# Feature jobs of an input projection: 512 columns and 4 k tiles a group instead of 256 and 8, and the middle adaLN row sums from group 14 on

## The chip, the cores and the metric

The kernel runs on one core of one Trainium2 chip. The metric is the device time of one execution in microseconds (us). Each of the core's engines works off its own list of instructions in order and waits on semaphores: PE multiplies matrices, DVE and ACT work on rows of 128 partitions, POOL fills memory here, and SP issues the DMAs that bring weights from memory.

## The reference, cut to what matters

One layer of a streaming encoder on 256 tokens of width 2048, all in float32.

```
mod = c @ w_ada + b_ada                          # 2048 x 12288
sh1, sc1, gt1, sh2, sc2, gt2 = split(mod, 6)
h = rmsnorm(x, g_mix) * (1 + sc1) + sh1
proj = h @ w_in                                  # 2048 x 5376
qa, ka, va, qr, kr, vr, gr = split(proj)
ya = sliding_window_attention(qa, ka, va, sinks) * beta_attn
yr = silu(gr) * head_group_norm(retention(qr, kr, vr), g_ret)
x = x + gt1 * (concat(ya, yr) @ w_out)
h2 = rmsnorm(x, g_ffn) * (1 + sc2) + sh2
x = x + gt2 * (square(relu(h2 @ w1)) @ w2)
out = rmsnorm(x, g_final)
```

## The kernel before, in words

Weights come in items of 1 MB (128 partitions x 2048 float32) through six slots of the buffer `stage`. An item is either a **group**, a piece of `w_in` or `w_out` that PE multiplies, or a **tile**, 128 rows of `w_ada` that DVE multiplies with `c` and adds to the row sums `acc` (line 960). The list `ITEMS` fixes the order of both: 16 tiles come before group 0, and `tiles_before(g)` (line 85) says how many come before group g. Tiles 16 to 31 complete the first modulation and 32 to 79 are the middle row sums, which begin at `SUM_FROM`. There are 58 groups before the MLP: groups 0 to 18 are the first half of the k tiles of `w_in`, 19 to 41 the second half, 42 to 57 `w_out`. `G_B` is 19 and `G_OA` is 42.

A group passes three engines. ACT rounds the weights to `w_hi` (line 440), DVE subtracts to get the rest `w_lo` (line 1013, called the split here), and PE adds up three products per tile: high by high, high by low, low by high. `w_hi` and `w_lo` have two halves each, so the rounding of group g waits until PE has finished group g - 2. In DVE's list the tiles that stand before group g come first, then the split of g, then whatever the loop at line 1169 puts behind it.

The projection is cut into **jobs**. A feature job (`feat`, line 713) computes 256 columns of `w_in`, transposed, in one group of 8 k tiles, and its result takes one PSUM bank. A token job (`tok`, line 736) computes 512 columns, 4 k tiles a group, and its result takes two banks. Two groups after a job's last one its result is taken out: in the first half by ACT (`keep_half`, line 483), in the second half by DVE (`take_out`, line 1153, behind the split).

The attention on 8 pairs of heads runs between the groups of the second half. `pair_at(g, step)` (line 266) says which pair is at which step in group g: scores on PE at step 1, logits on DVE at step 3 (line 1040), exponentials on ACT and sums on DVE at step 4, transposition on PE at step 5, product with the values on PE at step 6 (line 791), and at step 8 the result's high part on ACT (line 525) and low part on DVE (line 1074, `attention_tail`). A new pair starts every second group. PE waits for all 8 pairs (`att_ready`) between group 42 and the retention's products of queries and keys (line 803), and again before group 43. Group 42 itself waits for 4 pairs. After group 17 PE sums up the modulation, and DVE then modulates the second half of the activations (lines 999, 1019, 1025), for which group 19 waits.

Of the kernel before, what the change touches and what calls it, by code (L numbers as in the profile page):

```python
# [13 lines left out]
P = 128  # L14
D = 2048
T = 256
TT = T // P
KT = D // P
# [12 lines left out]
FEAT_COLS = 256  # L31
TOK_COLS = 512
# [3 lines left out]
Q0 = 0  # L36
KV0 = ATTN
QR0 = ATTN + 2 * KV_COLS
# [10 lines left out]
def w_in_jobs(k0, between):  # L49

    jobs = [("feat", KV0, k0, HALF)]
    jobs += [("feat", Q0 + FEAT_COLS * n, k0, HALF) for n in range(4)] + between
    jobs += [("feat", QR0 + FEAT_COLS * n, k0, HALF) for n in range(8)]
    jobs += [("tok", GR0 + TOK_COLS * n, k0, HALF) for n in range(2)]
    return jobs + [("tok", VR0, k0, HALF)]

# [2 lines left out]
JOBS += [("out_attn", TOK_COLS * n, 0, HALF) for n in range(STRIPS)]  # L59
JOBS += [("out_ret", TOK_COLS * n, HALF, HALF) for n in range(STRIPS)]  # L60
J_B = len(w_in_jobs(0, []))
J_BQ, J_BGR = J_B + 1, J_B + 14
J_OA = J_BGR + 3
J_OR = J_OA + STRIPS
J_MLP = J_OR + STRIPS
# [12 lines left out]

SH1, SC1, GT1, SH2, SC2, GT2 = (n * D for n in range(6))
MOD_UNITS = [(SH2, 0), (GT1, 1), (SC2, 0), (GT2, 1)]  # L80
SUM_FROM = 18
PRE = 5 * KT


def tiles_before(g):

    return KT + min(KT, (7 * g + 6) // 8) + min(3 * KT, max(0, (g - SUM_FROM) * 4 // 3))


ITEMS = [("tile", n) for n in range(KT)]  # L90
# [22 lines left out]
def build(nc, x, c, w_ada, b_ada, g_mix, w_in, beta_attn, sinks, g_ret, w_out, g_ffn, w1, w2,  # L113
          g_final, consts, decay_in, out):
    with ExitStack() as ctx:
# [114 lines left out]
        def group_source(j, q):  # L230

            kind, c0, k0, _ = JOBS[j]
            if kind == "feat":
                return w_in_v[:, k0:k0 + 8, c0:c0 + FEAT_COLS]
            w = w_in_v if kind == "tok" else w_out_v
            return w[:, k0 + 4 * q:k0 + 4 * q + 4, c0:c0 + TOK_COLS]

        def banks(j):
# [9 lines left out]
        def psum_of(j):  # L248

            b = banks(j)  # L250
            return ps_job[:, b[0], :].rearrange("p (k n) -> p k n", k=2) if len(b) == 1 else ps_job[:, b[0]:b[1] + 1, :]

        def result_of(j):

            kind, c0, _, _ = JOBS[j]
            if c0 == KV0:
                return k_dup[:, :, :]
            if c0 < KV0:
                return q_T[:, c0 // P:c0 // P + 2, :]
            if kind == "feat":  # L260
                return qk_ret[:, (c0 - QR0) // P:(c0 - QR0) // P + 2, :]
            if c0 < GR0:
                return v_ret[:, (c0 - VR0) // TOK_COLS, :, :]
            return gate[:, :, c0 - GR0:c0 - GR0 + TOK_COLS]

        def pair_at(g, step):

            b, odd = divmod(g - step - FIRST[J_BQ] - 1, 2)
            return b if not odd and 0 <= b < PAIRS else None

        block = ctx.enter_context(nc.Block())
# [406 lines left out]
        def _(pe):  # L678
# [34 lines left out]
            def half_feature_group(j, k0, ring):  # L713
# [7 lines left out]
                        last = nc.tensor.matmul(o, w_lo[:, ring, ws], act_hl[:, k0 + k, 0:T], start=False, stop=(k == 7))  # L721
                last.then_inc(group_used, 1)

            def feature_group(k0, ring, pair, last_group):

                for k in range(8):
                    kt = k0 + k
                    for e in range(2):
                        o = ps_job[:, 2 * pair + e, :]
                        ws = slice(k * FEAT_COLS + e * P, k * FEAT_COLS + (e + 1) * P)  # L730
                        nc.tensor.matmul(o, w_hi[:, ring, ws], act_hl[:, kt, :], start=(kt == 0), stop=False)  # L731
                        last = nc.tensor.matmul(o[:, T:2 * T], w_lo[:, ring, ws], act_hl[:, kt, 0:T], start=False,  # L732
                                                stop=last_group and k == 7)
                last.then_inc(group_used, 1)
# [25 lines left out]
                last.then_inc(kv_spread, 1)  # L760

            def scores(b):
                pe.wait_ge(evacuated, J_BQ + b // 2 + 1)
                if b:
                    pe.wait_ge(logits_ready, b)
                if b == SH2_PAIR:
# [64 lines left out]
            for j in range(J_MLP):  # L831
                kind, _, k0, _ = JOBS[j]
                for q in range(N_GROUPS[j]):
# [13 lines left out]
                        pe.wait_ge(ret_ready, 4 * q + 4)  # L847
                    if kind == "feat":
                        half_feature_group(j, k0, g % 2)
                    else:  # L850
                        token_group(act_hl, k0 + 4 * q, g % 2, j % 2, q == 0, q == N_GROUPS[j] - 1)
                    if g == G_B - 2:
# [523 lines left out]
```

## Time and profile before

| | us |
|---|---|
| median of 3 runs | 1222.36 (1220.56 to 1224.03) |
| profiled execution: its own time | 1223.27 |
| profiled execution: span from first to last instruction | 1221.5 |
| PE busy in the span | 1132.6 (93%) |
| DVE busy | 846.3 (69%) |
| ACT busy | 486.0 (40%) |

A row of the timeline gives the start and the duration in us, the engine, the line, the operation, what is written and read, the shapes, how many such instructions the row merges, and in brackets how long the engine was idle before and what ended that. Instructions overlap at their ends, so the step from one start to the next is the cost of an instruction in a chain of equal ones. Group 0 begins on PE at 68.9 us, group 19 at 188.48, group 42 at 356.08, and the last group before the MLP ends at 473.49.

### The profile page before, as it was taken

To read this page: it belongs to the slowest core of one execution; us is meant where nothing else is said; L and a number is where in the kernel's file an instruction comes from. 1 tells how busy PE (TensorE), PEld (TensorE's weight loads), DVE (VectorE), ACT (ScalarE), POOL (GpSimd) and SP (SyncE) were. 2 spreads that over 40 slices of the span, in tenths; PEclk is the share of its full clock that TensorE was granted. 3 is DMA by queue.
4 is the path that set the end of the run, shared out by engine and by line. 5 is a ranking of instruction groups with operands and counts; after the bars stand their busy time and mean duration, and the time that the engine had idled before them with its cause. 6 is when DMAs were issued, how large, how long until landed. Compare 5 with 4: busy or idle time off the path is not lost.

```text
span 1221.5 us, 15489 instructions
## 1 busy us (share of the span) xinstructions
PE 1132.6 (93%) x6163; PEld 974.9 (80%) x6163; DVE 846.3 (69%) x667; ACT 486.0 (40%) x492; POOL 22.4 (2%) x22
## 2 busy tenths in 40 slices
PE   0479999999999888999999999999999999999995
PEld 0479988799888767888888888888888888888884
DVE  5877779998998997775665555655555655555665
ACT  2233442554553334434333444333434333444341
POOL 2000000000000001000000000000000000000001
PEclk9779989999999898999999999999999999999998
DMA  9999979997897975466765657666666666655541
GB/s 364 397 314 333 361 273 335 336 348 290 325 368 287 340 255 195 140 221 221 259 241 180 193 179 264 218 239 182 195 191 239 224 239 182 190 177 201 178 172 69
DMA packets 165017, 302.67 MB, mean 248 GB/s; under 512 B 5104, under 2 KB 97904, under 8 KB 156400
## 3 DMA queue, kind: packets, MB, share of 16 engines
q1 hardware_dynamic: 164032, 299.65, 70.8%
q10 hardware_dynamic: 688, 2.40, 0.5%
q8 instruction: 29, 0.48, 0.2%
q14 instruction: 12, 0.10, 0.0%
q0 software_dynamic: 256, 0.05, 0.0%
HBM read 299.98 MB, written 2.10 MB: 247 GB/s over the span
## 4 chain that ended last, share of the span: by engine, by line
PE 79%; DVE 14%; issue 4%; DMA 2%; ACT 1%; ACTq 0%; DVEq 0%
PE ps_job L731 19%; PE ps_job L745 13%; PE ps_job L746 12%; PE ps_job L747 12%; PE ps_job L732 10%; DVE acc L960 4%; DVE w_lo L1013 4%; PE ps_job L719 3%; PE ps_job L721 3%; PE ps_job L720 3%; PE ps L705 1%; DMA stage<-in_w_ada 1%; ACT w_hi L440 1%; PE ps L695 1%; DMA cst<-in_consts 1%
## 5 line engine op out<-in xcount | busy, mean ns | idle before, releaser
L1013 DVE TENSOR_TENSOR w_lo<-stage,w_hi 128x2048 fp32r<-128x2048 f32 x186 | 426.1, 2291 | 248.7 <-ACT w_hi L440 248.6
L440 ACT ACTIVATE w_hi<-stage 128x2048 fp32r<-128x2048 f32 x186 | 356.3, 1916 | 529.1 <-PE ps_job L747 321.5
L731 PE MATMUL ps_job<-act_hl,w_hi 128*128 128x512 f32 x1024 | 361.9, 398 | 1.1 <-DVE w_lo L1013 1.1
L732 PE MATMUL ps_job<-act_hl,w_lo 128*128 128x256 f32 x1024 | 287.5, 281 | 0.0
L731 PEld LDWEIGHTS ps_job<-act_hl,w_hi 128*128 128x128 f32 x1024 | 192.4, 188 | 49.0 <-DVE w_lo L1013 1.4
L745 PE MATMUL ps_job<-w_hi,hid_hl 128*128 128x512 f32 x512 | 200.8, 392 | 0.0
L746 PE MATMUL ps_job<-w_lo,hid_hl 128*128 128x512 f32 x512 | 199.3, 389 | 0.0
L747 PE MATMUL ps_job<-w_hi,hid_hl 128*128 128x512 f32 x512 | 199.2, 389 | 0.0
L732 PEld LDWEIGHTS ps_job<-act_hl,w_lo 128*128 128x128 f32 x1024 | 193.4, 189 | 0.1
L960 DVE SCALAR_TENSOR_TENSOR acc<-stage,small,acc 128x2048 f32<-128x2048 f32 x80 | 187.7, 2347 | 5.6 <-DMA stage<-in_w_ada 3.3
L719 PE MATMUL ps_job<-act_hl,w_hi 128*128 128x256 f32 x416 | 121.4, 292 | 9.6 <-DVE act_hl L1027 9.6
L720 PE MATMUL ps_job<-act_hl,w_hi 128*128 128x256 f32 x416 | 119.9, 288 | 0.0
L721 PE MATMUL ps_job<-act_hl,w_lo 128*128 128x256 f32 x416 | 119.9, 288 | 0.0
L745 PE MATMUL ps_job<-w_hi,act_hl 128*128 128x512 f32 x256 | 106.3, 415 | 10.7 <-DVE w_lo L1013 10.7
L745 PEld LDWEIGHTS ps_job<-w_hi,hid_hl 128*128 128x128 f32 x512 | 96.1, 188 | 20.8 <-issue 1.0
L746 PEld LDWEIGHTS ps_job<-w_lo,hid_hl 128*128 128x128 f32 x512 | 96.1, 188 | 20.8 <-issue 1.0
L747 PEld LDWEIGHTS ps_job<-w_hi,hid_hl 128*128 128x128 f32 x512 | 96.1, 188 | 20.1
L746 PE MATMUL ps_job<-w_lo,act_hl 128*128 128x512 f32 x256 | 103.4, 404 | 0.0
L747 PE MATMUL ps_job<-w_hi,act_hl 128*128 128x512 f32 x256 | 103.0, 402 | 0.0
L719 PEld LDWEIGHTS ps_job<-act_hl,w_hi 128*128 128x128 f32 x416 | 82.2, 198 | 12.6 <-issue 11.7
L720 PEld LDWEIGHTS ps_job<-act_hl,w_hi 128*128 128x128 f32 x416 | 82.3, 198 | 0.0
L721 PEld LDWEIGHTS ps_job<-act_hl,w_lo 128*128 128x128 f32 x416 | 82.1, 197 | 0.0
(146 smaller groups left out, 736.5 us busy)
## 6 DMA issues: line engine op xcount, KB each, us to landing
stage<-in_w SPq DMA_DIRECT2D x128, 1024.0 KB, 5.3
stage<-in_w_ada SPq DMA_DIRECT2D x80, 1024.0 KB, 7.1
stage<-in_w_in SPq DMA_DIRECT2D x42, 1024.0 KB, 6.9
stage<-in_w_out SPq DMA_DIRECT2D x16, 1024.0 KB, 6.8
gate_rows<-in_w_ada SPq DMA_DIRECT2D x16, 1024.0 KB, 7.1
x_sb<-in_x ACTq DMA_DIRECT2D x1, 2048.0 KB, 14.0
out_y<-x_sb SPq DMA_DIRECT2D x8, 256.0 KB, 2.5
acc<-in_g_final SPq DMA_DIRECT2D x1, 1024.0 KB, 7.5
```

The source lines that it names most:

```text
L440: nc.scalar.activation(w_hi[:, ring, :], stage[:, slot, :], ACT.Copy).then_inc(hi_ready, 1)
L695: last = nc.tensor.matmul(ps[:, r % 4, e * T + t * P:e * T + (t + 1) * P], x_sb[:, t, k * P:(k + 1) * P], diag[:, t, :], start=True, stop= ...
L719: nc.tensor.matmul(o, w_hi[:, ring, ws], act_hl[:, k0 + k, 0:T], start=(k == 0), stop=False)
L720: nc.tensor.matmul(o, w_hi[:, ring, ws], act_hl[:, k0 + k, T:2 * T], start=False, stop=False)
L721: last = nc.tensor.matmul(o, w_lo[:, ring, ws], act_hl[:, k0 + k, 0:T], start=False, stop=(k == 7))
L731: nc.tensor.matmul(o, w_hi[:, ring, ws], act_hl[:, kt, :], start=(kt == 0), stop=False)
L732: last = nc.tensor.matmul(o[:, T:2 * T], w_lo[:, ring, ws], act_hl[:, kt, 0:T], start=False, stop=last_group and k == 7)
L745: nc.tensor.matmul(o, a_hi, wh, start=first_group and k == 0, stop=False)
L746: nc.tensor.matmul(o, a_hi, wl, start=False, stop=False)
L747: last = nc.tensor.matmul(o, a_lo, wh, start=False, stop=last_group and k == 3)
L960: nc.vector.scalar_tensor_tensor(out=acc[:, a, :], in0=stage[:, item % SLOTS, :], scalar=vec_T[:, V_C + k:V_C + k + 1], in1=acc[:, a, :], ...
L1013: nc.vector.tensor_tensor(w_lo[:, ring, :], stage[:, slot, :], w_hi[:, ring, :].bitcast(F32), ALU.subtract).then_inc(lo_ready, 1)
```

## The change

A new kind of job, `wide`, takes the place of the feature jobs for the queries of the attention and the queries and keys of the retention: 512 columns, two groups of 4 k tiles each, and two PSUM banks, each filled by two slices of 128 columns. The 12 feature jobs of each half become 6 wide jobs; keys and values of the attention stay a feature job. The number of groups, their bytes and their matmuls (48 of 256 columns in a group) stay. A row of weights that is read in one piece is 2 KB in place of 1 KB. Results are taken out half as often and twice as large. Every step of the attention moves one group later (`pair_at` subtracts 2 in place of 1). The middle row sums begin at group 14 in place of 18 and grow by 6 tiles in 5 groups in place of 4 tiles in 3 groups; both reach the last tile before group 54.

```diff
--- before.py
+++ after.py
@@ -49,8 +49,8 @@
 def w_in_jobs(k0, between):
 
     jobs = [("feat", KV0, k0, HALF)]
-    jobs += [("feat", Q0 + FEAT_COLS * n, k0, HALF) for n in range(4)] + between
-    jobs += [("feat", QR0 + FEAT_COLS * n, k0, HALF) for n in range(8)]
+    jobs += [("wide", Q0 + TOK_COLS * n, k0, HALF) for n in range(2)] + between
+    jobs += [("wide", QR0 + TOK_COLS * n, k0, HALF) for n in range(4)]
     jobs += [("tok", GR0 + TOK_COLS * n, k0, HALF) for n in range(2)]
     return jobs + [("tok", VR0, k0, HALF)]
 
@@ -59,7 +59,7 @@
 JOBS += [("out_attn", TOK_COLS * n, 0, HALF) for n in range(STRIPS)]
 JOBS += [("out_ret", TOK_COLS * n, HALF, HALF) for n in range(STRIPS)]
 J_B = len(w_in_jobs(0, []))
-J_BQ, J_BGR = J_B + 1, J_B + 14
+J_BQ, J_BGR = J_B + 1, J_B + 8
 J_OA = J_BGR + 3
 J_OR = J_OA + STRIPS
 J_MLP = J_OR + STRIPS
@@ -78,13 +78,13 @@
 
 SH1, SC1, GT1, SH2, SC2, GT2 = (n * D for n in range(6))
 MOD_UNITS = [(SH2, 0), (GT1, 1), (SC2, 0), (GT2, 1)]
-SUM_FROM = 18
+SUM_FROM = 14
 PRE = 5 * KT
 
 
 def tiles_before(g):
 
-    return KT + min(KT, (7 * g + 6) // 8) + min(3 * KT, max(0, (g - SUM_FROM) * 4 // 3))
+    return KT + min(KT, (7 * g + 6) // 8) + min(3 * KT, max(0, (g - SUM_FROM) * 6 // 5))
 
 
 ITEMS = [("tile", n) for n in range(KT)]
@@ -232,7 +232,7 @@
             kind, c0, k0, _ = JOBS[j]
             if kind == "feat":
                 return w_in_v[:, k0:k0 + 8, c0:c0 + FEAT_COLS]
-            w = w_in_v if kind == "tok" else w_out_v
+            w = w_in_v if kind in ("tok", "wide") else w_out_v
             return w[:, k0 + 4 * q:k0 + 4 * q + 4, c0:c0 + TOK_COLS]
 
         def banks(j):
@@ -248,6 +248,8 @@
         def psum_of(j):
 
             b = banks(j)
+            if JOBS[j][0] == "wide":
+                return ps_job[:, b[0]:b[1] + 1, :].rearrange("p b (k n) -> p (b k) n", k=2)
             return ps_job[:, b[0], :].rearrange("p (k n) -> p k n", k=2) if len(b) == 1 else ps_job[:, b[0]:b[1] + 1, :]
 
         def result_of(j):
@@ -256,16 +258,16 @@
             if c0 == KV0:
                 return k_dup[:, :, :]
             if c0 < KV0:
-                return q_T[:, c0 // P:c0 // P + 2, :]
-            if kind == "feat":
-                return qk_ret[:, (c0 - QR0) // P:(c0 - QR0) // P + 2, :]
+                return q_T[:, c0 // P:c0 // P + 4, :]
+            if kind == "wide":
+                return qk_ret[:, (c0 - QR0) // P:(c0 - QR0) // P + 4, :]
             if c0 < GR0:
                 return v_ret[:, (c0 - VR0) // TOK_COLS, :, :]
             return gate[:, :, c0 - GR0:c0 - GR0 + TOK_COLS]
 
         def pair_at(g, step):
 
-            b, odd = divmod(g - step - FIRST[J_BQ] - 1, 2)
+            b, odd = divmod(g - step - FIRST[J_BQ] - 2, 2)
             return b if not odd and 0 <= b < PAIRS else None
 
         block = ctx.enter_context(nc.Block())
@@ -721,6 +723,19 @@
                         last = nc.tensor.matmul(o, w_lo[:, ring, ws], act_hl[:, k0 + k, 0:T], start=False, stop=(k == 7))
                 last.then_inc(group_used, 1)
 
+            def wide_group(k0, ring, pair, first_group, last_group):
+
+                for k in range(4):
+                    a_hi, a_lo = act_hl[:, k0 + k, 0:T], act_hl[:, k0 + k, T:2 * T]
+                    for e in range(4):
+                        o = ps_job[:, 2 * pair + e // 2, e % 2 * T:(e % 2 + 1) * T]
+                        ws = slice(k * TOK_COLS + e * P, k * TOK_COLS + (e + 1) * P)
+                        opens, closes = first_group and k == 0 and e % 2 == 0, last_group and k == 3
+                        nc.tensor.matmul(o, w_hi[:, ring, ws], a_hi, start=opens, stop=False, skip_group_check=True)
+                        nc.tensor.matmul(o, w_hi[:, ring, ws], a_lo, start=False, stop=False, skip_group_check=True)
+                        last = nc.tensor.matmul(o, w_lo[:, ring, ws], a_hi, start=False, stop=closes, skip_group_check=True)
+                last.then_inc(group_used, 1)
+
             def feature_group(k0, ring, pair, last_group):
 
                 for k in range(8):
@@ -760,7 +775,7 @@
                 last.then_inc(kv_spread, 1)
 
             def scores(b):
-                pe.wait_ge(evacuated, J_BQ + b // 2 + 1)
+                pe.wait_ge(evacuated, J_BQ + b // 4 + 1)
                 if b:
                     pe.wait_ge(logits_ready, b)
                 if b == SH2_PAIR:
@@ -847,6 +862,8 @@
                         pe.wait_ge(ret_ready, 4 * q + 4)
                     if kind == "feat":
                         half_feature_group(j, k0, g % 2)
+                    elif kind == "wide":
+                        wide_group(k0 + 4 * q, g % 2, j % 2, q == 0, q == N_GROUPS[j] - 1)
                     else:
                         token_group(act_hl, k0 + 4 * q, g % 2, j % 2, q == 0, q == N_GROUPS[j] - 1)
                     if g == G_B - 2:
```

In the lists below `acc` rows are tiles, `w_lo` rows are splits, and the lines of the changed kernel have moved by 17 in most places. First DVE around the modulation, from the tile before the split of group 16 to the low parts of the modulated activations, before:

```order
L960 SCALAR_TENSOR_TENSOR acc<-stage,small,acc 128x2048
L1013 TENSOR_TENSOR w_lo<-stage,w_hi 128x2048
L960 SCALAR_TENSOR_TENSOR acc<-stage,small,acc 128x2048
L1013 TENSOR_TENSOR w_lo<-stage,w_hi 128x2048
L960 SCALAR_TENSOR_TENSOR acc<-stage,small,acc 128x2048
L1013 TENSOR_TENSOR w_lo<-stage,w_hi 128x2048
L1003 COPY small<-ps 128x8
L1004 SCALAR_TENSOR_TENSOR small<-ps,small 128x8
L1022 TENSOR_SCALAR xn_T<-xn_T,small 128x256 x8
L960 SCALAR_TENSOR_TENSOR acc<-stage,small,acc 128x2048
L1013 TENSOR_TENSOR w_lo<-stage,w_hi 128x2048
L1027 TENSOR_TENSOR act_hl<-xn_T,act_hl 128x4x256 x2
```

And the same stretch after the change:

```order
L977 SCALAR_TENSOR_TENSOR acc<-stage,small,acc 128x2048
L1030 TENSOR_TENSOR w_lo<-stage,w_hi 128x2048
L977 SCALAR_TENSOR_TENSOR acc<-stage,small,acc 128x2048 x2
L1030 TENSOR_TENSOR w_lo<-stage,w_hi 128x2048
L977 SCALAR_TENSOR_TENSOR acc<-stage,small,acc 128x2048 x2
L1030 TENSOR_TENSOR w_lo<-stage,w_hi 128x2048
L977 SCALAR_TENSOR_TENSOR acc<-stage,small,acc 128x2048 x2
L1030 TENSOR_TENSOR w_lo<-stage,w_hi 128x2048
L1020 COPY small<-ps 128x8
L1021 SCALAR_TENSOR_TENSOR small<-ps,small 128x8
L1039 TENSOR_SCALAR xn_T<-xn_T,small 128x256 x8
L977 SCALAR_TENSOR_TENSOR acc<-stage,small,acc 128x2048 x2
L1030 TENSOR_TENSOR w_lo<-stage,w_hi 128x2048
L1044 TENSOR_TENSOR act_hl<-xn_T,act_hl 128x4x256 x2
```

Before groups 16, 17, 18 and 19 stand two tiles each in place of one; before group 15 (not shown) stands one in place of none.

Next DVE from the tile before the split of group 43 to the split of group 45; the `act_hl` row is the last pair's `attention_tail`, `decay` the retention's decayed products. Before:

```order
L960 SCALAR_TENSOR_TENSOR acc<-stage,small,acc 128x2048
L1013 TENSOR_TENSOR w_lo<-stage,w_hi 128x2048
L1076 SCALAR_TENSOR_TENSOR act_hl<-ps,small,act_hl 128x256
L1167 TENSOR_TENSOR v_ret<-ps_job,v_ret 128x1024
L960 SCALAR_TENSOR_TENSOR acc<-stage,small,acc 128x2048
L1013 TENSOR_TENSOR w_lo<-stage,w_hi 128x2048
L1202 TENSOR_TENSOR decay<-ps,decay 128x384 x4
L960 SCALAR_TENSOR_TENSOR acc<-stage,small,acc 128x2048 x2
L1013 TENSOR_TENSOR w_lo<-stage,w_hi 128x2048
```

After:

```order
L977 SCALAR_TENSOR_TENSOR acc<-stage,small,acc 128x2048
L1030 TENSOR_TENSOR w_lo<-stage,w_hi 128x2048
L1184 TENSOR_TENSOR v_ret<-ps_job,v_ret 128x1024
L977 SCALAR_TENSOR_TENSOR acc<-stage,small,acc 128x2048 x2
L1030 TENSOR_TENSOR w_lo<-stage,w_hi 128x2048
L1093 SCALAR_TENSOR_TENSOR act_hl<-ps,small,act_hl 128x256
L1219 TENSOR_TENSOR decay<-ps,decay 128x384 x4
L977 SCALAR_TENSOR_TENSOR acc<-stage,small,acc 128x2048
L1030 TENSOR_TENSOR w_lo<-stage,w_hi 128x2048
```

The last pair's low part has moved from behind the split of group 43 to behind the split of group 44, and there are two tiles between these splits in place of one.

Last PE around group 42: `probs_T,v_att` rows are the last pair's product with the values, `qk_ret` the retention's queries and keys; what an instruction waits for stands in brackets. Before, the start of group 42 and its end:

```order
L746 MATMUL ps_job<-w_lo,act_hl 128x512
L747 MATMUL ps_job<-w_hi,act_hl 128x512
L797 MATMUL ps<-probs_T,v_att 64x128 [waits probs_T_ready]
L800 MATMUL ps<-probs_T,v_att 64x128 x2
L797 MATMUL ps<-probs_T,v_att 64x128
L800 MATMUL ps<-probs_T,v_att 64x128 x2
L745 MATMUL ps_job<-w_hi,act_hl 128x512 [waits att_ready,evacuated,lo_ready]
L746 MATMUL ps_job<-w_lo,act_hl 128x512
```

```order
L746 MATMUL ps_job<-w_lo,act_hl 128x512
L747 MATMUL ps_job<-w_hi,act_hl 128x512
L809 MATMUL ps<-qk_ret 128x256 [waits att_ready]
L809 MATMUL ps<-qk_ret 128x256
```

After, the end of group 42 and what follows:

```order
L762 MATMUL ps_job<-w_hi,act_hl 128x512
L812 MATMUL ps<-probs_T,v_att 64x128 [waits probs_T_ready]
L815 MATMUL ps<-probs_T,v_att 64x128 x2
L812 MATMUL ps<-probs_T,v_att 64x128
L815 MATMUL ps<-probs_T,v_att 64x128 x2
L824 MATMUL ps<-qk_ret 128x256 [waits att_ready]
L824 MATMUL ps<-qk_ret 128x256
```

The product with the values has moved from the front of group 42 to its back, just ahead of the wait for `att_ready`.

## Rows read from the trace of the kernel before

**Rows 1.** The page, part 1: busy time and share of each engine.
```profile
PE 1132.6 (93%) x6163; PEld 974.9 (80%) x6163; DVE 846.3 (69%) x667; ACT 486.0 (40%) x492; POOL 22.4 (2%) x22
```

**Rows 2.** Windows: stretch, PE, PEld, DVE, ACT, POOL busy, TensorE clock, DMA share, GB/s.
```profile
135.00:165.00 30.00, 30.00 (x178) 26.74 (x177) 21.44 (x11) 13.62 (x10) 0.00 (x0) 1.00 0.93 338
...
255.00:285.00 30.00, 30.00 (x256) 28.39 (x255) 29.50 (x36) 16.35 (x36) 0.00 (x0) 1.00 0.92 323
...
345.00:375.00 30.00, 30.00 (x153) 25.18 (x152) 27.36 (x19) 10.16 (x9) 0.00 (x0) 1.00 1.01 373
```

**Rows 3.** Timeline of ACT: start, us, work, idle before and its releaser.
```profile
88.68 1.92 ACT L440 ACTIVATE w_hi<-stage 128x2048 fp32r<-128x2048 f32 x1 [3.36 <-PE ps_job L721]
...
94.44 1.92 ACT L440 ACTIVATE w_hi<-stage 128x2048 fp32r<-128x2048 f32 x1 [3.36 <-PE ps_job L721]
...
151.75 1.92 ACT L440 ACTIVATE w_hi<-stage 128x2048 fp32r<-128x2048 f32 x1 [3.07 <-PE ps_job L747]
...
157.19 1.92 ACT L440 ACTIVATE w_hi<-stage 128x2048 fp32r<-128x2048 f32 x1 [3.52 <-PE ps_job L747]
```

**Rows 4.** Timeline of DVE, groups 15, 16 and 19.
```profile
153.69 2.29 DVE L1013 TENSOR_TENSOR w_lo<-stage,w_hi 128x2048 fp32r<-128x2048 f32 x1 [3.17 <-ACT w_hi L440]
...
159.13 2.29 DVE L1013 TENSOR_TENSOR w_lo<-stage,w_hi 128x2048 fp32r<-128x2048 f32 x1 [0.89 <-ACT w_hi L440]
...
181.52 2.34 DVE L960 SCALAR_TENSOR_TENSOR acc<-stage,small,acc 128x2048 f32<-128x2048 f32 x1
...
183.78 2.28 DVE L1013 TENSOR_TENSOR w_lo<-stage,w_hi 128x2048 fp32r<-128x2048 f32 x1
```

**Rows 5.** Timeline of PE: first matmul of group 27.
```profile
243.13 0.50 PE L745 MATMUL ps_job<-w_hi,act_hl 128*128 128x512 f32 x1 [2.06 <-DVE w_lo L1013]
```

**Rows 6.** Timeline of DVE in group 30.
```profile
263.47 0.68 DVE L1167 TENSOR_TENSOR qk_ret<-ps_job,qk_ret 128x512 f32<-128x512 f32 x1
...
264.07 1.14 DVE L1051 SCALAR_TENSOR_TENSOR probs_odd<-cst,ps 128x128 f32<-128x128 f32 x4
...
266.57 2.35 DVE L960 SCALAR_TENSOR_TENSOR acc<-stage,small,acc 128x2048 f32<-128x2048 f32 x1
```

**Rows 7.** Timeline of ACT, DVE and PE, groups 43 and 44.
```profile
355.17 1.92 ACT L440 ACTIVATE w_hi<-stage 128x2048 fp32r<-128x2048 f32 x1 [2.50 <-PE ps_job L747]
...
361.95 1.91 ACT L440 ACTIVATE w_hi<-stage 128x2048 fp32r<-128x2048 f32 x1 [4.50 <-PE ps_job L747]
...
357.13 2.28 DVE L1013 TENSOR_TENSOR w_lo<-stage,w_hi 128x2048 fp32r<-128x2048 f32 x1
...
359.33 0.48 DVE L1076 SCALAR_TENSOR_TENSOR act_hl<-ps,small,act_hl 128x256 fp32r<-128x256 f32 x1
...
359.73 1.21 DVE L1167 TENSOR_TENSOR v_ret<-ps_job,v_ret 128x1024 f32<-128x1024 f32 x1
...
363.90 2.29 DVE L1013 TENSOR_TENSOR w_lo<-stage,w_hi 128x2048 fp32r<-128x2048 f32 x1 [0.70 <-ACT w_hi L440]
...
385.23 2.29 DVE L1013 TENSOR_TENSOR w_lo<-stage,w_hi 128x2048 fp32r<-128x2048 f32 x1 [2.55 <-ACT w_hi L440]
...
355.49 0.66 PE L800 MATMUL ps<-probs_T,v_att 128*64 128x128 f32 x6
...
361.69 5.40 PE L809 MATMUL ps<-qk_ret 128*128 128x256 f32 x32
```

**Rows 8.** Timeline of DVE and PE, group 48.
```profile
398.49 4.80 DVE L960 SCALAR_TENSOR_TENSOR acc<-stage,small,acc 128x2048 f32<-128x2048 f32 x2
...
403.21 2.29 DVE L1013 TENSOR_TENSOR w_lo<-stage,w_hi 128x2048 fp32r<-128x2048 f32 x1
...
405.55 0.79 PE L745 MATMUL ps_job<-w_hi,act_hl 128*128 128x512 f32 x1 [3.18 <-DVE w_lo L1013]
```

**Rows 9.** Windows, as in Rows 2, of groups 27 and 48.
```profile
243.10:250.50 7.40, 7.37 (x25) 5.65 (x26) 7.26 (x13) 2.25 (x6) 0.00 (x0) 0.77 0.98 360
...
404.90:414.10 9.20, 8.55 (x25) 6.79 (x26) 9.20 (x12) 0.97 (x3) 0.00 (x0) 0.63 0.98 351
```

## The prediction

> **What bounds the kernel now.** I began with the page: PE is busy for 93% of the span, DVE for 69% [rows 1]. Such shares mix stages, so I cut the projection into windows. From 135 to 165 us, at the end of the first half, PE is busy for all 30 us at the full clock and DVE for 21.4; from 255 to 285 us, amid the attention, PE is again busy for all 30 us, but DVE for 29.5 [rows 2]. So PE sets the pace in both, and DVE has nearly nothing to spare in the second. The timeline says the same: ACT rounds a group's weights as soon as PE frees the buffer, and in the first half these releases follow each other by 94.44 - 88.68 = 5.76 us for a feature group and 157.19 - 151.75 = 5.44 us for a token group [rows 3].
>
> PE does stop for DVE in some places. Those that the change touches are group 19, which waits for the modulated activations, group 27, where it stood for 2.06 us waiting for a split [rows 5], and group 48, where it stood for 3.18 us for the same reason [rows 8]. Between group 42 and the retention's products of queries and keys it did not stop: the products begin at 361.69, as the last matmul of group 42 drains [rows 7].
>
> **Wide jobs on PE: nothing.** A wide group has the 48 matmuls of 256 columns that a feature group has, 5.76 us of them. What no row of before shows is 256 columns with the bank changing every third matmul. A token group changes banks every third matmul too, and costs 5.44 us for 24 matmuls of 512 columns, less than 48 of 256. The difference, 0.32 us for 24 more matmuls, is 13 ns a matmul; had each of some 8 bank changes in a wide group that price, the 24 wide groups would cost 24 x 8 x 0.013 = 2.5 us. From below, no gain: PE never waits for a weight load there. I take 0, since the token row shows changes at no visible price.
>
> The Trainium skill, "TensorE: Matmul & The Clock Gate", section "A second HAM failure mode: psum-queue depth-cycling", tells of a kernel that cycled through PSUM banks between matmul groups and whose clock then swung between its half and full rate. Here the token groups of 146 to 165 us lie in a window with a granted clock of 1.00 [rows 2], so the trace speaks against it; by that rule the wide groups would be slower, which is the last rival below.
>
> **Weights and taking out: nothing.** Twice as long pieces may land sooner, but no rounding in the first half waits for a DMA: it is PE that ends its idle time [rows 3]. The three items a group before groups 16 to 19 raise the demand for a while; the DMA engines are 0.93 busy there [rows 2], and it is the six slots and PE's and DVE's longer periods that carry it. DVE's take_out costs 0.60 us for 512 elements a partition (263.47 to 264.07) [rows 6], and 1.21 us for 1024 [rows 7]: two small ones equal one large.
>
> **Row sums from group 14: 3.9 us late, then made up.** Before groups 15 to 19 there now stand 1, 2, 2, 2, 2 tiles for 0, 1, 1, 1, 1. A tile costs DVE 183.78 - 181.52 = 2.26 us [rows 4], a split about 2.2. Group 15's tile fits into the 3.17 us that DVE idled before that split. Groups 16 and 17 have 0.89 us of idle time each [rows 4] for 2.26 us, so the splits come 1.4 and 2.7 us later; PE had about 1 us in hand, and group 17 starts 1.7 us late. The modulation's sum behind it, and all that DVE does with it, move by 1.7. The tile that DVE works off between modulating and the split of group 19 stands on this path (181.52) [rows 4], and now there are two: 2.26 more, so group 19 starts 3.9 us late.
>
> From there to group 27 DVE has less to do than before: 9 tiles for 11, and only one pair's logits for two, as the attention begins a group later. Logits cost 266.57 - 264.07 = 2.5 us [rows 6], so 2 x 2.26 + 2.5 = 7.0 us less. The lateness of 3.9 is covered, and PE's stop of 2.06 us at group 27 goes. In the window of that group the clock is 0.77 for 7.4 us [rows 9]: half of full speed for (1 - 0.77) x 2 x 7.4 = 3.4 us, which costs 1.7. I count stop and clock as payment for PE's own delays at groups 19 to 26, whose clock dip may be longer too, and take 0 for the whole stage. The bounds are -1.5 and +1.7.
>
> **Middle of the attention: nothing.** From group 25 to 43 DVE has 22 tiles for 25 (3 fewer: 6.8 us), but PE is the one that is full [rows 2]. DVE's logits and the large take_out now fall into the same, odd groups, and the next split comes later; I reckon that PE loses up to 2 us at single groups and gains as much at others. Bounds: -6.8 (DVE was the bound after all) and +2.
>
> **The last pair before the retention: +6.1 us.** This is the largest term. Its low part now stands behind the split of group 44. That split needs ACT's rounding of group 44, which waits for the end of group 42; PE waits for the low part directly after group 42, and the retention's products, group 43 and all else queue behind PE's wait. Before, the low part stood behind the split of group 43 and was ready at 359.8, 2 us ahead of the end of group 42 (ACT's row at 361.95 is released by it). Now, with the times of before [rows 7]: ACT rounds group 43 from 355.17, its split runs from 357.13 to 359.3; no low part here; take_out until 360.5; two tiles until 365.0, in place of one; the split of group 44 until 367.3 (its rounding is done at 363.9, so the tiles and not ACT decide); the low part, 0.48, until 367.8. PE's products begin there in place of 361.69: 6.1 us later. The last pair's product with the values, about 1 us of PE, lies inside this wait. Without the second tile the price would be 3.8; if DVE were ahead by all 6.8 us, ACT would decide: rounding until 363.9, then 2.2 and 0.5, or 366.6, which is 4.9.
>
> **The clock behind that wait: +1.7 us.** PE stands still for about 5 us. Behind its 2.06 us at group 27 the window lost 1.7 us to the half clock; behind the 3.18 us at group 48 the window has 0.63 over 9.2 us, 6.8 us at half speed, which cost 3.4 [rows 9]. I take the smaller; the bounds are 0 and 3.4. The retention's products take 5.4 us [rows 7], so the dip falls on them.
>
> **Group 48: -2.3 us.** The two tiles from 398.49 to 403.21 kept PE waiting [rows 8]; now one stands there, and one more before group 49, where DVE had about as much in hand as PE had in its dip. Group 48 gains 2.3 us. From group 49 to 54 both versions have 8 tiles, and DVE sets the pace, so the gain stays. Bounds: 0 (group 49 waits instead) and -5.7 (with the dip of 3.4).
>
> **The sum.** 0 + 0 + 0 + 6.1 + 1.7 - 2.3 = +5.5 us. The profiled execution took 1223.27 us, 1.8 more than its span; so 1228.8 us, or 1227.9 on the scale of the median of 1222.36. The MLP is untouched. I predict 1228.
>
> **The rivals.**
> - *The wait is given back.* Behind the retention's start DVE idled before the splits of groups 44 and 46, 0.70 and 2.55 us [rows 7]. If DVE uses PE's stop to get ahead and no clock dip follows, 6.1 - 2.3 - 0.7 - 2.55 = +0.6 us remain: 1223.0. For it: groups 47 to 54 are DVE's. Against: the products that DVE waits for are late by the same 6.1, so it can get ahead by tiles alone, and no more of them stand there.
> - *Faster: DVE was the bound.* If the 29.5 of 30 us mean that PE's fullness only mirrors DVE, three tiles fewer move group 41's end forward by 6.8 us, and the stop and dip at group 27 go (1.7 more). Then -6.8 - 1.7 + 6.1 - 2.3 = -4.7: 1217.7. It decides from the point at which a split is what PE waits for in groups 28 to 42. Against: the windows and the stretch have hardly any idle PE time.
> - *Slower still.* Bank changes at 13 ns (2.5 us) or the long dip (1.7 more) on top of the forecast: 1230 to 1232.
> - *The clock swings with the banks.* If each wide job brought one half-clock stretch like group 27's, 12 x 1.7 = 20 us: 1248.
>
> **How the numbers follow.** A measurement of this kernel tells about 0.3%, 3.7 us, from no change, so slower begins at 1226.0 and faster ends at 1218.7. The forecast gets 58%, given back 22%, faster 10%, slower still 8%, the swinging clock 2%. The forecast's own range is 1224.5 to 1231.5, by the bounds of the dip (0 to 3.4) and of group 48; about a tenth of it lies below 1226. Slower: 52 + 8 + 2 + some 3 of the second case = 65%; no change: 19 + 6 = 25%; faster: 10%. The range goes from 1222.5, which takes in most of the second case, to 1232.5.
>
> **What would show it.** In the new trace PE should have a gap of about 5 us before the retention's queries and keys, ended by DVE's `act_hl` row, and the products should follow at a lower clock. Group 19 should start near 192.4, group 27 within 1.5 us of 243.1, group 42 near 356, and the gap before group 48 should fall below 1 us. Releases in the wide groups of the first half should still be 5.76 us apart. I am wrong if that gap before the products is under 3 us, if group 42 starts before 352 (then DVE was the bound), or if the wide groups take over 5.9 us.

## The result and the profile after

| | before, us | after, us |
|---|---|---|
| median of 4 runs | 1222.12 (1220.56 to 1224.03) | 1233.83 (1230.83 to 1238.14) |
| profiled execution | 1223.27 | 1230.83 |
| its span | 1221.5 | 1229.0 |

The ratio is 1.0101, with a 95% interval from 1.0073 to 1.0129: 11.7 us slower, where 5.6 were forecast and 1232.5 was the end of the range. The profiled execution is the fastest of the four, only 7.6 us over the one of before; the rows below are its rows unless they are said to be another's.

The first half went as forecast. In the timeline of ACT the rounding of groups 4 and 5 is released by the ends of two wide groups; as in [rows 3] these are 5.76 us apart.

```profile
87.98 1.92 ACT L442 ACTIVATE w_hi<-stage 128x2048 fp32r<-128x2048 f32 x1 [3.84 <-PE ps_job L736]
...
93.74 1.92 ACT L442 ACTIVATE w_hi<-stage 128x2048 fp32r<-128x2048 f32 x1 [2.93 <-PE ps_job L736]
```

ACT's rounding of groups 17, 18 and 19 waited for a DMA, which the forecast did not expect. It cost nothing: the splits behind it start when DVE's tiles end (166.85, 173.77 and 187.32), which is later than the end of each rounding.

```profile
162.89 1.92 ACT L442 ACTIVATE w_hi<-stage 128x2048 fp32r<-128x2048 f32 x1 [3.57 <-DMA stage<-in_w_in]
...
170.56 1.92 ACT L442 ACTIVATE w_hi<-stage 128x2048 fp32r<-128x2048 f32 x1 [5.74 <-DMA stage<-in_w_in]
...
178.44 1.91 ACT L442 ACTIVATE w_hi<-stage 128x2048 fp32r<-128x2048 f32 x1 [5.05 <-DMA stage<-in_w_in]
```

The timeline of PE shows the main places where PE stopped (the stop is the time in brackets): groups 16, 17 and 19, the transpositions of three pairs, the retention's products (L824), groups 48, 49 and 54. Rows 243.13 and 405.55 of before [rows 5, 8] are answered by 242.95, without a stop, and by 414.98.

```profile
162.26 0.50 PE L760 MATMUL ps_job<-w_hi,act_hl 128*128 128x512 f32 x1 [0.43 <-DVE w_lo L1030]
...
169.19 0.50 PE L760 MATMUL ps_job<-w_hi,act_hl 128*128 128x512 f32 x1 [1.19 <-DVE w_lo L1030]
...
192.02 0.55 PE L721 MATMUL ps_job<-act_hl,w_hi 128*128 128x256 f32 x1 [6.49 <-DVE act_hl L1044]
...
242.95 0.39 PE L760 MATMUL ps_job<-w_hi,act_hl 128*128 128x512 f32 x1
...
264.90 0.63 PE L801 MATMUL ps<-cst,probs_odd 128*128 128x128 f32 x4 [1.87 <-DVE act_hl L1093]
...
295.01 0.63 PE L801 MATMUL ps<-cst,probs_odd 128*128 128x128 f32 x4 [0.98 <-DVE act_hl L1093]
...
344.91 0.63 PE L801 MATMUL ps<-cst,probs_even 128*128 128x128 f32 x4 [0.76 <-DVE act_hl L1093]
...
358.43 0.47 PE L760 MATMUL ps_job<-w_hi,act_hl 128*128 128x512 f32 x1
...
370.86 8.10 PE L824 MATMUL ps<-qk_ret 128*128 128x256 f32 x32 [5.64 <-DVE act_hl L1093]
...
414.98 0.50 PE L760 MATMUL ps_job<-w_hi,act_hl 128*128 128x512 f32 x1 [0.72 <-DVE w_lo L1030]
...
423.46 0.50 PE L760 MATMUL ps_job<-w_hi,act_hl 128*128 128x512 f32 x1 [2.75 <-DVE w_lo L1030]
...
459.17 0.50 PE L760 MATMUL ps_job<-w_hi,act_hl 128*128 128x512 f32 x1 [2.90 <-DVE w_lo L1030]
```

Read the starts, not the stops alone: group 42 starts 2.4 us later than before (358.43 for 356.08), the products 9.2 us later (370.86 for 361.69) [rows 7], and group 48 9.4 us later (414.98 for 405.55) [rows 8].

The same can be read from ACT, whose rounding of a group is released when PE ends the group two before. The rounding of group 43 starts 3.0 us later than before (358.12 for 355.17) [rows 7], and that of group 51, which shows the end of group 49, 11.2 us later. The first two rows are of the changed kernel, the last is of the kernel before:

```profile
358.12 1.92 ACT L442 ACTIVATE w_hi<-stage 128x2048 fp32r<-128x2048 f32 x1 [3.56 <-PE ps_job L762]
...
430.92 1.91 ACT L442 ACTIVATE w_hi<-stage 128x2048 fp32r<-128x2048 f32 x1 [8.20 <-PE ps_job L762]
```

```profile
419.71 1.92 ACT L440 ACTIVATE w_hi<-stage 128x2048 fp32r<-128x2048 f32 x1 [3.52 <-PE ps_job L747]
```

The chain behind the long stop stands in the timeline of DVE. It is the sequence that was worked out, about 3 us later: split of group 43, take_out, two tiles in one row, split of group 44, low part.

```profile
360.07 2.29 DVE L1030 TENSOR_TENSOR w_lo<-stage,w_hi 128x2048 fp32r<-128x2048 f32 x1 [1.84 <-ACT w_hi L442]
362.28 1.22 DVE L1184 TENSOR_TENSOR v_ret<-ps_job,v_ret 128x1024 f32<-128x1024 f32 x1
363.41 4.80 DVE L977 SCALAR_TENSOR_TENSOR acc<-stage,small,acc 128x2048 f32<-128x2048 f32 x2
368.13 2.28 DVE L1030 TENSOR_TENSOR w_lo<-stage,w_hi 128x2048 fp32r<-128x2048 f32 x1
370.33 0.48 DVE L1093 SCALAR_TENSOR_TENSOR act_hl<-ps,small,act_hl 128x256 fp32r<-128x256 f32 x1
```

The windows (stretch, five engines, TensorE clock, DMA share, GB/s) show the clock from the last product with the values to group 43, and in group 49. The clock is a mean over the stretch. Taken as a mix of full and half speed, a mean of 0.77 over 14.6 us is 6.7 us at half speed, over 7.5 us 3.4 us.

```profile
364.10:378.70 14.60, 8.96 (x45) 7.79 (x45) 8.27 (x7) 2.27 (x2) 0.00 (x0) 0.77 0.87 327
423.40:430.90 7.50, 7.44 (x25) 5.94 (x26) 7.50 (x8) 0.00 (x0) 0.00 (x0) 0.77 1.00 366
```

### The profile page after: what moved, and what is told of

Same layout as the page of the kernel before. It is cut to its first block, busy times and chain, and to the rows that moved or that the text cites. A ratio compares the mean times of both kernels' runs of the same rounds, so it can differ in the third digit from the quotient of the medians.

```text
span 1229.0 us, 15467 instructions
## 1 busy us (share of the span) xinstructions
PE 1130.6 (92%) x6163; PEld 973.4 (79%) x6163; DVE 846.2 (69%) x661; ACT 485.7 (40%) x486; POOL 22.4 (2%) x22
## 4 chain that ended last, share of the span: by engine, by line
PE 79%; DVE 14%; issue 4%; DMA 2%; ACT 1%; ACTq 0%; DVEq 0%
PE ps_job L746 19%; PE ps_job L760 11%; PE ps_job L762 11%; PE ps_job L761 11%; PE ps_job L747 10%; DVE acc L977 5%; DVE w_lo L1030 4%; PE ps_job L734 3%; PE ps_job L736 3%; PE ps_job L735 3%; PE ps L707 2%; DMA stage<-in_w_ada 1%; ACT w_hi L442 1%; PE ps L697 1%; PE ps L824 1%
## 5 line engine op out<-in xcount | busy, mean ns | idle before, releaser
L747 PE MATMUL ps_job<-act_hl,w_lo 128*128 128x256 f32 x1024 | 286.8, 280 | 0.0
L746 PEld LDWEIGHTS ps_job<-act_hl,w_hi 128*128 128x128 f32 x1024 | 192.3, 188 | 48.5 <-DVE w_lo L1030 1.3
L747 PEld LDWEIGHTS ps_job<-act_hl,w_lo 128*128 128x128 f32 x1024 | 193.2, 189 | 0.1
L760 PE MATMUL ps_job<-w_hi,act_hl 128*128 128x512 f32 x256 | 104.6, 408 | 10.1 <-DVE w_lo L1030 10.0
L734 PE MATMUL ps_job<-act_hl,w_hi 128*128 128x256 f32 x384 | 110.1, 287 | 0.0
L735 PE MATMUL ps_job<-act_hl,w_hi 128*128 128x256 f32 x384 | 109.0, 284 | 0.0
L736 PE MATMUL ps_job<-act_hl,w_lo 128*128 128x256 f32 x384 | 109.0, 284 | 0.0
L762 PE MATMUL ps_job<-w_hi,act_hl 128*128 128x512 f32 x256 | 101.0, 395 | 0.0
L734 PEld LDWEIGHTS ps_job<-act_hl,w_hi 128*128 128x128 f32 x384 | 74.1, 193 | 2.3 <-issue 2.3
L735 PEld LDWEIGHTS ps_job<-act_hl,w_hi 128*128 128x128 f32 x384 | 74.2, 193 | 0.0
L736 PEld LDWEIGHTS ps_job<-act_hl,w_lo 128*128 128x128 f32 x384 | 74.1, 193 | 0.0
```

The lines of the kernel that those rows point to most:

```text
L734: nc.tensor.matmul(o, w_hi[:, ring, ws], a_hi, start=opens, stop=False, skip_group_check=True)
L735: nc.tensor.matmul(o, w_hi[:, ring, ws], a_lo, start=False, stop=False, skip_group_check=True)
L736: last = nc.tensor.matmul(o, w_lo[:, ring, ws], a_hi, start=False, stop=closes, skip_group_check=True)
L760: nc.tensor.matmul(o, a_hi, wh, start=first_group and k == 0, stop=False)
L762: last = nc.tensor.matmul(o, a_lo, wh, start=False, stop=last_group and k == 3)
```

## The experiments

The ratio is to the kernel before, timed in turns with each on the same chip. The texts set off below are what was expected ahead of each run. They weigh theories: A, the attention's step and PE's stop for the last pair, with the clock behind it; B, the wide jobs or the early row sums; C, that the clock is no part of it; D is explained where it comes up.

| run | median, us | range, us | ratio, 95% interval |
|---|---|---|---|
| changed kernel again | 1234.65 | 1230.82 to 1235.82 | 1.0095 (1.0081 to 1.0110) |
| wide jobs alone | 1222.64 | 1219.77 to 1224.57 | 1.0006 (0.9997 to 1.0016) |
| wide jobs and row sums | 1222.91 | 1216.98 to 1227.81 | 1.0006 (0.9991 to 1.0021) |
| attention a group later, alone | 1227.79 | 1226.43 to 1228.94 | 1.0045 (1.0032 to 1.0058) |
| row sums alone | 1219.71 | 1216.79 to 1226.77 | 0.9984 (0.9970 to 0.9998) |
| attention later and row sums | 1231.61 | 1229.08 to 1232.42 | 1.0076 (1.0063 to 1.0088) |
| changed, stop filled | 1230.16 | 1229.34 to 1230.56 | 1.0068 (1.0056 to 1.0080) |
| changed, last pair first | 1225.77 | 1225.54 to 1228.14 | 1.0033 (1.0021 to 1.0045) |
| before, three stops filled | 1220.51 | 1216.88 to 1223.13 | 0.9989 (0.9977 to 1.0002) |
| row sums, three stops filled | 1216.51 | 1216.18 to 1218.52 | 0.9960 (0.9948 to 0.9972) |
| before, two tiles moved | 1216.34 | 1214.55 to 1216.82 | 0.9951 (0.9940 to 0.9963) |
| the same, one stop filled | 1215.14 | 1212.73 to 1216.52 | 0.9943 (0.9930 to 0.9955) |

**The changed kernel again.** No edit.

> The changed kernel once more, for its spread and a second profile. Both theories expect 1231 to 1238 us; if the spread of the first four runs (1230.8, 1231.0, 1236.7, 1238.1) comes from half-clock stretches of TensorE that some executions have and others not, a slow one shows one or two more such stretches of 3.4 or 6.8 us in its rows than the profile at 1230.83, and nothing else that differs by more than 1 us.

The profile fell on an execution of 1234.64 us. Its stops are those of 1230.83 within 0.1 us; group 54 stops for 2.87 us in place of 2.90. But the windows behind that stop differ: in the faster execution (first fence, the changed kernel) the clock is full, in this one (second fence) it is 0.56 over 7.8 us, 6.9 us at half speed. In the profile of the kernel before (third fence) it is 0.72 over 6.1 us there, 3.4 us at half speed.

```profile
459.00:465.10 6.10, 5.93 (x26) 4.90 (x27) 6.07 (x9) 2.01 (x6) 0.00 (x0) 1.00 0.56 182
```

```profile
458.90:466.70 7.80, 6.93 (x18) 5.50 (x19) 7.76 (x9) 1.93 (x5) 0.00 (x0) 0.56 0.56 167
```

```profile
448.90:455.00 6.10, 6.09 (x20) 4.84 (x21) 6.07 (x8) 1.93 (x5) 0.00 (x0) 0.72 0.62 187
```

So the same stop of the changed kernel is answered by the clock in one execution and not in another, which is about 3 of the 3.8 us between the two.

**The parts one by one.** The edits, each made or taken back by itself:

```diff
-            b, odd = divmod(g - step - FIRST[J_BQ] - 2, 2)
+            b, odd = divmod(g - step - FIRST[J_BQ] - 1, 2)
-SUM_FROM = 14
+SUM_FROM = 18
-... max(0, (g - SUM_FROM) * 6 // 5))
+... max(0, (g - SUM_FROM) * 4 // 3))
```

Wide jobs and row sums, without the attention's step:

> The changed kernel with the attention back at its old group (pair_at subtracts 1). Theory A (the loss is the last pair's low part, for which PE waits before the retention, and the clock behind it): the 5.6 us gap and the dip behind it go, and so do the short waits before the transpositions: 1218 to 1222 us. Theory B (wide groups or the early row sums cost the time): 1228 us or more.

Attention a group later, alone:

> The kernel before with nothing but the attention one group later (pair_at subtracts 2). Theory A: a gap of about 4 us before the retention's queries and keys (one tile stands there, not two) and a dip of 1.7 to 3.4 us behind it: 1227 to 1231 us. Theory B: no change from 1222, within 2 us.

Wide jobs alone:

> The wide jobs alone: attention at its old group, middle row sums from group 14 back to 18 at the old rate. Theory A: 1220 to 1224 us, as before. Theory B with the wide groups as its cause: 1226 us or more; with the row sums as its cause: 1222.

Row sums alone:

> The kernel before with the middle row sums from group 14 on (6 tiles in 5 groups) and nothing else. Theory A: group 19 late by 3.5 us, made up by group 28, one gap less before group 48 and one more before group 49: 1220 to 1224 us. Theory B (the early row sums cost): 1225 us or more.

Attention later and row sums:

> Feature jobs as before, but both the attention one group later and the row sums from group 14 on. If the 6 us by which the changed kernel is slower than the attention's shift alone come from the second tile before the split of group 44 (2.3 us longer wait, and a dip of 6.8 in place of 3.4 us), this is as slow as the changed kernel, 1231 to 1235. If they need the wide jobs, whose larger take_out falls into the same groups as the logits, it is near 1228.

Theory A, the attention's step, holds for the greater part: without it the change costs 0.0006 of the time, no more than can be measured, and alone it makes a ratio of 1.0045, 5.5 us. Without it the products follow group 42 with no gap (the run of wide jobs and row sums, first row; its 1222.91 us lies just above what was expected). Alone, its gap is 3.71 us, with one tile in DVE's chain (second row), and with the row sums 5.64 us (third row):

```profile
360.83 5.40 PE L824 MATMUL ps<-qk_ret 128*128 128x256 f32 x32
...
367.34 7.17 PE L809 MATMUL ps<-qk_ret 128*128 128x256 f32 x32 [3.71 <-DVE act_hl L1076]
...
369.06 8.31 PE L809 MATMUL ps<-qk_ret 128*128 128x256 f32 x32 [5.64 <-DVE act_hl L1076]
```

The 5.64 us are the changed kernel's gap, and the ratio there is 1.0076: the second tile before the split of group 44 makes the greater part of the rest. The parts don't add up: 1.0045 and 0.9984 would make 1.0029. Wide jobs on top make 1.0095; the intervals of the two ratios overlap, so a small cost of the wide jobs on top of the other two stays open.

The row sums alone bear on the stage that was forecast as made up. This profile is of the slowest of twelve executions, 1226.77 us, 7 us above their median. Group 19 stops for 6.41 us, and group 42 starts at 359.37, 3.3 us later than before.

```profile
192.87 0.55 PE L719 MATMUL ps_job<-act_hl,w_hi 128*128 128x256 f32 x1 [6.41 <-DVE act_hl L1027]
...
246.09 0.50 PE L745 MATMUL ps_job<-w_hi,act_hl 128*128 128x512 f32 x1
...
359.37 0.50 PE L745 MATMUL ps_job<-w_hi,act_hl 128*128 128x512 f32 x1
...
406.39 0.50 PE L745 MATMUL ps_job<-w_hi,act_hl 128*128 128x512 f32 x1 [0.71 <-DVE w_lo L1013]
...
414.88 0.50 PE L745 MATMUL ps_job<-w_hi,act_hl 128*128 128x512 f32 x1 [2.71 <-DVE w_lo L1013]
```

Its last two rows are groups 48 and 49: the stop moves from the one to the other.

But these 3.3 us are not the price of the row sums. In the run of wide jobs and row sums (profile of 1218.87 us) groups 27 and 42 start at 244.95 and 355.22, so group 42 is 0.9 us early; with the row sums and three stops filled (below, profile of 1216.61 us) it starts at 356.28.

```profile
244.95 0.50 PE L760 MATMUL ps_job<-w_hi,act_hl 128*128 128x512 f32 x1
...
355.22 0.50 PE L760 MATMUL ps_job<-w_hi,act_hl 128*128 128x512 f32 x1
```

```profile
356.28 0.50 PE L746 MATMUL ps_job<-w_hi,act_hl 128*128 128x512 f32 x1
```

What parts the profiles of 1226.77 and 1218.87 us lies between 288 and 300 us, where PE sums up a part of the modulation and goes on with the scores and the next group. The windows of the row sums alone (first fence) show some 6.8 us at half speed there, those of wide jobs and row sums (second fence) none. These two kernels differ in the wide jobs as well; but the row sums with stops filled have feature jobs too, and are not late at group 42.

```profile
289.40:294.50 5.10, 5.10 (x42) 5.08 (x41) 5.00 (x3) 4.04 (x7) 0.00 (x0) 0.82 0.97 354
294.50:299.60 5.10, 5.10 (x25) 4.45 (x25) 4.68 (x12) 0.00 (x0) 2.29 (x2) 0.51 1.03 409
```

```profile
288.30:293.00 4.70, 4.70 (x47) 4.69 (x47) 4.59 (x3) 4.04 (x7) 0.27 (x1) 1.00 0.78 271
293.00:299.40 6.40, 6.40 (x55) 5.93 (x52) 6.30 (x11) 0.00 (x0) 2.02 (x2) 1.00 1.02 382
```

The same place is slow in the changed kernel: at the sums PE works at 0.74 of the clock, behind a stop of 0.98 us (295.01 above). With attention later and row sums but no wide jobs (second fence) it is 0.98, behind a stop of 0.46 us; but in the kernel before (third fence) it is 0.98 too, behind a stop of 0.99 us, so the length of the stop alone does not tell.

```profile
295.00:300.70 5.70, 5.69 (x40) 5.68 (x40) 5.70 (x4) 3.17 (x7) 0.00 (x0) 0.74 1.01 393
```

```profile
295.00:300.00 5.00, 4.69 (x44) 4.71 (x46) 4.96 (x6) 4.04 (x7) 0.32 (x1) 0.98 1.03 383
```

```profile
287.44 0.63 PE L786 MATMUL ps<-cst,probs_odd 128*128 128x128 f32 x4 [0.99 <-DVE act_hl L1076]
...
287.40:292.50 5.10, 5.06 (x46) 4.78 (x46) 5.07 (x5) 3.19 (x7) 0.68 (x1) 0.98 0.99 379
```

The roundings of groups 34 and 36 stand 22.2 us apart in all four profiles that hold the three parts (the changed kernel twice, the stop filled, the last pair first), and 20.1 us in the one without wide jobs.

**The stop filled.** Ahead of PE's wait for the last pair:

```diff
                     if g == G_OA:
+                        pe.wait_ge(evacuated, jobs_out_before(j + 1))
+                        for n in range(22):
+                            nc.tensor.matmul(ps_job[:, 0, :], act_hl[:, 8, 0:P], act_hl[:, 8, :], start=True, stop=True)
                         pe.wait_ge(att_ready, PAIRS)
```

> The changed kernel with 22 idle-time matmuls of 512 columns (5.0 us, their result is never read) between the last pair's product with the values and PE's wait for its low part; the wait itself stays where it is. Theory A (stop plus clock): the products of queries and keys still begin near 371, but run at full clock, 5.4 us in place of 8.1, so 2.7 us less than the changed kernel's run in the same call, and group 44 near 386.5. Theory C (the clock is no part of it, the products are slow because they read what DVE and DMA contend for): they take 8 us again and the time does not move.

The products begin where they did, and take 5.50 us for 8.10: the clock behind the stop is a part of its price, 2.6 us. The medians differ by 4.5 us, but they were not timed together; by the ratios it is 3.3.

```profile
365.96 5.32 PE L883 MATMUL ps_job<-act_hl 128*128 128x512 f32 x22
...
371.67 5.50 PE L824 MATMUL ps<-qk_ret 128*128 128x256 f32 x32 [0.39 <-DVE act_hl L1096]
```

**The last pair first.** On DVE, ahead of the tiles of group 44, and likewise on ACT ahead of its rounding:

```diff
                     g = FIRST[j] + q
+                    if pair_at(g, 8) == PAIRS - 1:
+                        attention_tail(PAIRS - 1)
                     for i in range(ITEM_OF_GROUP[g - 1] + 1 if g else 0, ITEM_OF_GROUP[g]):
```

> The changed kernel with nothing moved but the last pair: its high part stands ahead of ACT's rounding of group 44 and its low part ahead of DVE's two tiles and split of group 44. Theory A: the gap before the products falls from 5.6 to about 1.2 us (0.5 on ACT, 0.5 on DVE, semaphores), the dip goes, and group 43 begins 6 to 7 us earlier: 1225 to 1228 us. Theory B (the gap is a symptom and DVE's load decides): the lost time comes back at the next splits and the time stays above 1230.

The gap falls to 1.08 us, the clock stays up, and the time falls to 1225.77, from a ratio of 1.0095 to 1.0033: 7.6 us by the ratios. Nothing is changed here but the last pair's place in the two lists, so this much of the loss is shown to be its wait and the clock behind it. The 4 us that are left against the kernel before are not.

```profile
366.12 5.50 PE L826 MATMUL ps<-qk_ret 128*128 128x256 f32 x32 [1.08 <-DVE act_hl L1095]
```

**Three stops filled.** `fill` issues unread matmuls into free PSUM ahead of the wait for a group; before groups 19, 48 and 54 in the kernel before, and 19, 49 and 54 with the row sums.

```diff
+FILLER = {19: 10, 48: 12, 54: 11}
...
+                    if g in FILLER:
+                        fill(j, q, FILLER[g])
                     pe.wait_ge(lo_ready, ITEM_OF_GROUP[g] + 1)
```

> The kernel before with PE kept busy in three of its waits by matmuls whose result is never read: 10 before group 19, 12 before group 48, 11 before group 54 (512 columns, 2.3 to 2.7 us, less than the waits of 2.8, 3.2 and 2.9). The waits stay. Theory A (each stop of over 2 us brings a half-clock stretch that then costs 1.7 to 3.4 us): the stretches at 190, 405 and 449 us go, 1213 to 1218 us, and the runs lie closer together. Theory C (the clock falls for other reasons): 1222, as before.

> The early row sums alone, with 24 such matmuls before group 19, 10 before group 49 and 11 before group 54. Theory A: the spread of the early row sums alone (1216.8 to 1226.8) shrinks to 2 us, near its low end or below: 1213 to 1217 us. Theory C: median near 1220 and the spread stays.

In the kernel before this missed what was expected: 1220.51, and a ratio that does not rule out no change, though the profile (1217.15) has a full clock in groups 48 and 54, as its windows show, and its executions did not draw together: they range over 6.2 us.

```profile
403.70:413.40 9.70, 9.37 (x40) 7.43 (x41) 9.70 (x11) 2.32 (x3) 0.00 (x0) 1.00 0.97 357
446.10:453.50 7.40, 7.34 (x32) 6.06 (x33) 7.03 (x9) 3.40 (x6) 0.00 (x0) 1.00 0.68 193
```

Where the other executions lost it stays open; the stops at group 27 and in the modulations were not filled. With the row sums it came as theory A has it: 1216.51, all six executions within 2.4 us, against 10 us in twelve without the filling.

**Two tiles moved.** To `tiles_before` of the kernel before:

```diff
+        + (g >= 7) + (g >= 15) - (g >= 48) - (g >= 54)
```

> The kernel before with two tiles moved and nothing else: one each to before groups 7 and 15, where none stood and DVE idled 3.2 us and more, away from before groups 48 and 54. Theory D (early row sums cost where DVE's list has no room, groups 16 to 19, and pay where PE waits for it, groups 48 and 54): no delay at group 19, gaps at 48 and 54 down from 3.2 and 2.9 to under 1 us with no stretch of half clock behind them: 1213 to 1217 us. If the tiles come back as waits at the groups behind, as they did at group 49: 1220 or more.

1216.34, 0.5% faster than before and the best edit of one line. The gaps before groups 48 and 54 are 0.72 and 0.46 us (first fence) for 3.18 [rows 8] and 2.91 (second fence, of the kernel before), and the window of groups 48 and 49 has the full clock.

```profile
403.72 0.50 PE L746 MATMUL ps_job<-w_hi,act_hl 128*128 128x512 f32 x1 [0.72 <-DVE w_lo L1014]
...
443.67 0.50 PE L746 MATMUL ps_job<-w_hi,act_hl 128*128 128x512 f32 x1 [0.46 <-DVE w_lo L1014]
```

```profile
448.91 0.50 PE L745 MATMUL ps_job<-w_hi,act_hl 128*128 128x512 f32 x1 [2.91 <-DVE w_lo L1013]
```

```profile
403.70:413.40 9.70, 9.42 (x40) 7.47 (x41) 9.70 (x11) 4.72 (x7) 0.00 (x0) 1.00 0.94 350
```

The same with ten unread matmuls before group 19:

> The same with 10 unread matmuls before group 19. Theory A: 1 to 2 us below the run without them.

1215.14, 1.2 us less, though the two intervals overlap. It is the fastest of all: 6.7 us under the kernel before and some 19 under the changed one.

## Why the prediction was wrong

The direction and the place were right, the size was half of what came. Step by step, with its own words:

- *Wide jobs on PE: nothing; weights and taking out: nothing.* Right where they stand alone: 5.76 us a group, and 1.0006 for the wide jobs alone. The last rival, a clock that swings with the banks, fell with it. (The bank of a wide group changes every sixth matmul, not every third as is said there; the 8 changes in 48 matmuls that are reckoned with are right.) That the slots would carry the third item was wrong, three roundings waited for a DMA, but DVE's tiles ended later still.
- *Row sums from group 14: 3.9 us late, then made up.* **This failed at group 27.** Group 19 came 3.5 us late and group 27 at 242.95, both as said. But an equal start at group 27 is not an equal state: the attention begins a group later in the changed kernel, so a pair's transposition and scores, 1.6 us of PE, stand behind group 27 and no longer ahead of it, and some 1.4 us of the lateness were still there. With the attention at its old place group 27 starts 1.8 and 3.0 us late (244.95 and 246.09). Up to group 42 the row sums have no fixed price: it started between 0.9 us early and 3.3 us late, and in the two profiles at these ends the clock between 288 and 300 us makes most of the difference.
- *Middle of the attention: nothing.* **This failed.** The rounding of group 43, with which the chain before the retention begins, came 3.0 us late; that is what this term and the one before cost together. The three stops before transpositions, 1.87, 0.98 and 0.76 us, are the loss at single groups that was bounded at 2 us, but no gain at others answered them, and behind the second one the clock fell: 0.74 over 5.7 us. Some 2 us are lost there, between the roundings of groups 34 and 36. Why the clock falls there in all four profiles with the three parts, and less in the one without wide jobs, stays open.
- *The last pair before the retention: +6.1.* Right: from the rounding of group 43 to the products it is 12.74 us, before 6.52; 6.2 more. The chain on DVE is the one written down, and the last pair first takes it away. It only began 3.0 us late, which makes the 9.2.
- *The clock behind that wait: +1.7.* Mis-sized: 8.10 for 5.40 us, 2.7; I took the smaller of two rows.
- *Group 48: -2.3, "so the gain stays".* **This failed too.** Group 48 stopped for 0.72 us in place of 3.18, as said. But group 49 has the tile that was taken from group 48, stopped for 2.75 us and ran with a half clock, so most of it was given back by group 50: 11.9 us late behind the retention's products (9.2 and 2.7), the kernel is still 11.2 us late at the rounding of group 51. The term is -0.7. The bound of 0 named this and I did not take it. Two tiles moved keeps the gain, since it puts the tiles where DVE idled.

The corrections are +3.0 (the two terms at nothing), +0.1, +1.0 and +1.6; with 5.5 they make 11.2, for 11.7 measured in the first timing and 12.9 in the second. All are read from one profile against one of before, and such profiles differ by the luck of the clock: at group 54 this one had the full clock where before had 0.72, and it ended only 7.6 us later. So the sum is good to some 3 us, and its closeness to the median is in part luck.

## What to carry to other kernels

A step that moves work behind a later item of an in-order queue inherits all that the queue holds ahead of it: list it, and ask who waits at the end. When a stage seems made up because an instruction starts at its old time, check that the same work lies ahead of it. Work taken from an item that others wait for must go to where the engine idles, not to the next item.

## What the runs showed of the hardware

Stops of about 2.9 us on PE were followed by a full clock in one execution of the changed kernel and by 6.9 us at half speed in another, at the same place. The stop of 5.64 us was followed by 32 matmuls in 8.10 us, and by the same 32 in 5.50 us where unread matmuls filled it. The row sums alone ranged over 10 us in twelve executions and the version with unread matmuls in its stops over 2.4 in six; that the clock behind these stops makes the range is likely, but not shown, since the same filling in the kernel before left 6.2 us. A single profile of such a kernel can lie far from its median: that of the row sums alone lay 7 us above.
